# HGRN2 heads: the ones-product over the squared output behind three k tiles of the next slab

## Chip, cores and metric

The kernel runs on one core of a Trainium2 chip. The metric is the time on the device in microseconds; the times shown are medians of several runs of the same program. All times inside the program are read from one profiled execution, in microseconds from the start of its span.

## What is computed

One layer of a hybrid backbone (D = 1024) runs over 128 context tokens and 512 latent tokens, 640 in all: FFN 1, a mixer with a retention branch (4 heads) and an HGRN2 branch (8 heads), FFN 2. The part of the HGRN2 branch that the change is about:

```python
of2, sf2 = gla_scan(q, 1.0 - f_f, iv, jnp.log(f_f), s0_hg[:, 0])
ob2, sb2 = gla_scan(flip(q), flip(1.0 - f_b), flip(iv), flip(jnp.log(f_b)), s0_hg[:, 1])
o_hg = head_rms(of2 + flip(ob2)) * lp['hg_norm_w'].astype(f32).reshape(HG_HEADS, HG_DV)
o_hg = o_hg.reshape(B, L, HG_VW) * jax.nn.silu(hog.astype(f32))
# head_rms(x) = x * rsqrt(mean(x * x, axis=-1) + EPS), per head and token
```

## The kernel before

All activations lie transposed, features on the 128 partitions and the 640 tokens along the free dimension. A weight matrix is streamed as slabs of 128 output features: SP loads a slab of 512 KB into `raw` (three slots), it is split into a rounded high part `w_hi` and a rest `w_lo` (by GpSimd at L324 and L326, or by ScalarE at L333 and VectorE at L338 in the HGRN2 heads), and TensorE multiplies. `project` (L353) does one slab: 8 k tiles, each with three products (w_hi with h_hi, w_hi with h_lo, w_lo with h_hi) over two halves of 320 tokens, so 6 matmuls a k tile, all recorded at L348. The result is gathered in `acc[0]` or `acc[1]`; with `ks` a call does some of the k tiles only, and the waits (slab split, `acc` evacuated) stand only in front of k tile 0. The five slabs of an HGRN2 head (F, B, Q, O, V) use acc 0, 1, 0, 1, 0, and the six of a retention head acc 0, 1, 0, 1, 0, 1, so slab 4 of one HGRN2 head and slab 0 of the next share acc 0. ScalarE copies each slab out of `acc` into `pre` (`hg_evac`, L1024; `ret_evac`, L1396).

The HGRN2 heads are software-pipelined by hand. `hg_body_pe(pe, m, name, i)` (L1306) does on TensorE what is left of head m, interleaved with the slabs of head i = m + 1: the transposes of v (`hg_vt_pe`, L1252), eight score units (`hg_unit_pe`, L1265), transposes and products for the state (`hg_kt_pe`, `hg_kv_pe`), the output (`hg_out_pe`, L1292 and L1297, into mix 0), and at the end `hg_ss_pe` (L1300 to L1304): with a matrix of ones, into mix 1, it sums the squared output over the 128 features, for the root mean square. It waits for `hg_osq`. Seven bodies run in a loop (L1698), the eighth stands behind it and has retention slabs 0 to 4 in the place of the next head's.

On ScalarE `hg_act` (L1053) and `hg_start_act` (L1026) hold the order. At the end of a head: sigmoids and logarithms of the next head (L1043 to L1051), then

```python
            act.wait_ge(hg_o, m + 1)
            act.activation(o_sq[:], mix_r[0][:, 0:T], ACT.Square).then_inc(hg_osq, 1)
            next_evac(4)
...
            act.wait_ge(hg_ss, m + 1)
            act.activation(halves(o_sq[:]), mix_v[1], ACT.Ln, bias=eps[:, 0:1], scale=1.0 / HG_DV).then_inc(mixed[1], 1)
            act.wait_ge(mixed[1], Uses.hg[1] + HG1 * (m + 1))
            act.activation(o_rstd[:], o_sq[:], ACT.Exp, scale=-0.5).then_inc(hg_rstd, 1)
```

(L1090 to L1098), then the split L333 of the next head's slab 2, a wait for `hg_out`, the load of `s_in`, and the copy of the transposed v, `v_tok` ("hg_v" in the trace, L1059). VectorE (`hg_dve`, L1202) multiplies the output by weight and gate (L1240), makes the running sums of the next head (`hg_sums_dve`, L1184), and then o_hg = gated output times o_rstd (L1246), which signals `hg_out`. Behind the last head `ret_tables_load` (L1352) waits for `hg_out` and issues the loads of the rotation tables from ScalarE's queue; `ret_tables_act` and `ret_tables_dve` (L1374 to L1377) make decay matrices from them, and `ret_dve` rotates keys and queries (L1468 to L1473) for `ret_scores_pe` (L1538).

Of the kernel before, what the change touches and what calls it, by code (L numbers as in the profile page):

```python
# [36 lines left out]
KT = D_MODEL // P  # L37
# [6 lines left out]
HG_HEADS, HG_DK, HG_DV = 8, 128, 128  # L44
# [132 lines left out]
def build(nc, d):  # L177

    ctx = ExitStack()
    with ctx:  # L180
        def sb(name, shape, dt=F32, scope=ctx):
            return scope.enter_context(nc.sbuf_tensor(name, shape, dt))
# [6 lines left out]
        h_hi, h_lo = sb("h_hi", [P, KT, T + 2], F32R), sb("h_lo", [P, KT, T + 2], F32R)  # L189
# [163 lines left out]
        def project(pe, name, p, i, src_hi, src_lo, k_tiles=KT, ks=None, tiles_done=None):  # L353

            ks = ks or range(k_tiles)
            if ks[0] == 0:
                pe.wait_ge(split_done, ST.after(name, p, i))
                pe.wait_ge(evacuated[ST.phase[name][2][p]], ST.uses(name, p, i))  # L360
            for k in ks:
                if tiles_done:
                    pe.wait_ge(tiles_done[0], tiles_done[1] + k + 1)
                products(pe, name, p, k, src_hi, src_lo, k_tiles)
# [49 lines left out]
        class Uses:  # L414
# [3 lines left out]
            hg = [norm2[0], norm2[1] + 1]  # L418
            ret = [hg[0] + HG0 * HG_HEADS, hg[1] + HG1 * HG_HEADS]
# [3 lines left out]
        def mix_free(pe, g, n):  # L423

            pe.wait_ge(mixed[g], n)
# [492 lines left out]
        def u_base(f, c):  # L918
            return (f - 1) * (D_FF // P) + sum(FF_CHUNKS[:c])
# [380 lines left out]
        def hg_ss_pe(pe, m):  # L1300
            pe.wait_ge(hg_osq, m + 1)
            for b in range(2):
                last = pe.matmul(mix[1][:, b, 0:HT], ones[:], o_sq[:, b * HT:(b + 1) * HT], start=True, stop=True)
            last.then_inc(hg_ss, 1)  # L1304

        def hg_body_pe(pe, m, name, i):  # L1306

            def next_head(p, ks=None):
                project(pe, name, p, i, h_hi, h_lo, ks=ks)

            next_head(0)
            hg_vt_pe(pe, m)
            next_head(1, range(0, 2))
            hg_unit_pe(pe, m, 0)
            next_head(1, range(2, 5))
            hg_unit_pe(pe, m, 1)
            next_head(1, range(5, 8))
            next_head(2, range(0, 1))
            hg_unit_pe(pe, m, 2)
            next_head(2, range(1, 3))  # L1320
            hg_unit_pe(pe, m, 3)
            next_head(2, range(3, 6))
            hg_unit_pe(pe, m, 4)
            next_head(2, range(6, 8))
            next_head(3, range(0, 1))
            hg_unit_pe(pe, m, 5)
            next_head(3, range(1, 4))
            hg_unit_pe(pe, m, 6)
            next_head(3, range(4, 6))
            hg_unit_pe(pe, m, 7)  # L1330
            next_head(3, range(6, 8))
            next_head(4, range(0, 1))
            hg_kt_pe(pe, m)
            next_head(4, range(1, 3))
            hg_kv_pe(pe, m)
            next_head(4, range(3, 6))
            hg_out_pe(pe, m)
            next_head(4, range(6, 8))
            hg_ss_pe(pe, m)


# [338 lines left out]
        @block.tensor  # L1680
        def _(pe):
            pe.sem_inc(slab_done, CREDIT)
            pe.sem_inc(evacuated[0], 1)
            pe.sem_inc(evacuated[1], 1)
            pe.sem_inc(mixed[0], 1)
            pe.sem_inc(mixed[1], 1)
            pe.wait_ge(ones_set, 1)
            pe.wait_ge(silu_col_done, 1)
            mix_free(pe, 0, Uses.norm1[0])
            head_pe(pe)  # L1690
            for c in range(len(FF_CHUNKS)):
                ff_pe(pe, 1, c, u_base(1, c), Uses.norm2[1])

            pe.wait_ge(in_tab, 32)
            project_scaled(pe, "hg", 1, Uses.norm2[1])
            project(pe, "hg", 3, 0, h_hi, h_lo, tiles_done=(hlo_done, TILES[1, None]))
            project(pe, "hg", 4, 0, h_hi, h_lo)
            with pe.Fori(1, HG_HEADS) as h:  # L1698
                hg_body_pe(pe, h - 1, "hg", h)

            hg_body_pe(pe, HG_HEADS - 1, "ret", 0)
            project(pe, "ret", 5, 0, h_hi, h_lo)
            ret_vt_pe(pe, 0)
            with pe.Fori(1, RET_HEADS) as h:
                project(pe, "ret", 0, h, h_hi, h_lo)
                ret_rot_pe(pe, h - 1)
                project(pe, "ret", 1, h, h_hi, h_lo)
                ret_scores_pe(pe, h - 1)
                project(pe, "ret", 2, h, h_hi, h_lo)
                ret_kv_pe(pe, h - 1)  # L1710
                project(pe, "ret", 3, h, h_hi, h_lo)
                ret_out_pe(pe, h - 1)
                project(pe, "ret", 4, h, h_hi, h_lo)
                ret_ss_pe(pe, h - 1)
                project(pe, "ret", 5, h, h_hi, h_lo)
                ret_vt_pe(pe, h)
            m = RET_HEADS - 1

            project(pe, "gpre", 0, 0, h_hi, h_lo)
            ret_rot_pe(pe, m)  # L1720
            project(pe, "gpre", 1, 0, h_hi, h_lo, ks=range(0, 5))
            ret_scores_pe(pe, m)
            project(pe, "gpre", 1, 0, h_hi, h_lo, ks=range(5, 8))
            ret_kv_pe(pe, m)
            project(pe, "gpre", 2, 0, h_hi, h_lo)
            ret_out_pe(pe, m)
            project(pe, "gpre", 3, 0, h_hi, h_lo, ks=range(0, 4))
            ret_ss_pe(pe, m)
            project(pe, "gpre", 3, 0, h_hi, h_lo, ks=range(4, 8))
            project(pe, "gmid", 0, 0, hg_hi, hg_lo, tiles_done=(part_lo, 0))  # L1730
            project(pe, "gmid", 1, 0, ret_hi, ret_lo, tiles_done=(part_lo, KT))
            project(pe, "gmid", 2, 0, h_hi, h_lo)
            project(pe, "gmid", 3, 0, h_hi, h_lo)
            with pe.Fori(1, KT - 2) as n:
                project(pe, "gmid", 0, n, hg_hi, hg_lo)
                project(pe, "gmid", 1, n, ret_hi, ret_lo)
                project(pe, "gmid", 2, n, h_hi, h_lo)
                project(pe, "gmid", 3, n, h_hi, h_lo)
            for n in range(2):
                project(pe, "gend", 2 * n, 0, hg_hi, hg_lo)  # L1740
                project(pe, "gend", 2 * n + 1, 0, ret_hi, ret_lo)
            for k in range(KT):
                project(pe, "wo", k % 4, k // 4, h_hi, h_lo, tiles_done=(part_lo, 2 * KT) if k == 0 else None)
            for c in range(len(FF_CHUNKS)):
                ff_pe(pe, 2, c, u_base(2, c), Uses.norm4[1])
            norm_pe(pe, 3, 1, Uses.norm4[1])
# [203 lines left out]
```

## Time and profile before

| | |
|---|---|
| median of 3 runs | 2011.21 us (2010.11 to 2014.35) |
| profiled execution, its own time | 2018.18 us |
| its span, first to last instruction | 2016.4 us |
| TensorE busy (matmul) | 1959.9 us, 97% of the span |
| VectorE / ScalarE / GpSimd busy | 1057.9 / 513.5 / 751.4 us |
| HGRN2 heads in the trace | about 640 to 1030 us |

Busy time of TensorE is from modelled ends, so it says that the engine has work nearly always, not how long a matmul takes by itself; start times are the better measure. A timeline row gives start, duration, engine, line and tile; in brackets stands idle time in front of it and what released it.

### The profile page before, as it was taken

The page shows a single profiled execution, that of the slowest core. Times are in us where ns is not written, and L with a number is a line of the kernel's source. Part 1 is how long each engine was busy: PE and PEld are TensorE (multiplying, and loading weights), DVE is VectorE, ACT ScalarE, POOL GpSimd, SP SyncE. Part 2 cuts the span into 40 slices and gives each one's busy share as a digit, 9 for nine tenths or more (in the row PEclk, how much of TensorE's full clock was granted, in tenths as well). Part 3 has the DMA queues.
Part 4 walks back from the last instruction along what each step waited for, and adds up shares of the span by engine and source line. Part 5 has one row for each costly group of instructions (what it writes and reads, how often), then busy time and mean ns, then how long its engine had stood idle before and what let it go on. Part 6 is the DMA issues. An engine that isn't in the chain of part 4 may idle for free.

```text
span 2016.4 us, 33682 instructions
## 1 busy us (share of the span) xinstructions
PE 1959.9 (97%) x13180; PEld 1936.9 (96%) x13180; DVE 1057.9 (52%) x1547; ACT 513.5 (25%) x751; POOL 751.4 (37%) x398
## 2 busy tenths in 40 slices
PE   8998999999989999999999999999999999999998
PEld 8998999999988999999999999999999999999997
DVE  1588787678657888888842333301348321221124
ACT  1311110010346655566642113200123101100111
POOL 2266665655520000000032332454543455455552
PEclk9799999999999999999999999999999999999999
DMA  7243443443221111111131121122222222121222
GB/s 286 74 167 126 151 141 136 157 146 125 74 65 56 55 57 47 57 57 47 48 91 63 49 70 53 63 65 81 74 73 65 82 85 84 62 84 63 83 67 79
DMA packets 53642, 176.80 MB, mean 88 GB/s; under 512 B 6976, under 2 KB 11840, under 8 KB 53184
## 3 DMA queue, kind: packets, MB, share of 16 engines
q1 hardware_dynamic: 48816, 170.06, 25.2%
q10 hardware_dynamic: 4752, 5.69, 0.9%
q8 instruction: 54, 0.88, 0.2%
q14 instruction: 20, 0.16, 0.0%
HBM read 171.00 MB, written 4.72 MB: 87 GB/s over the span
## 4 chain that ended last, share of the span: by engine, by line
PE 83%; DVE 8%; ACT 4%; issue 4%; DMA 0%; ACTq 0%; DVEq 0%; POOL 0%; SPq 0%; POOLq 0%
PE acc L348 72%; PE mix L1265 4%; PE mix L455 3%; DVE h_lo L605 1%; DVE ada_prod L478 1%; DVE x_norm L585 1%; PE mix L547 1%; PE mix L1569 1%; PE mix L1553 1%; DVE hg_bf L1192 1%; DVE hg_pb L1192 1%; ACT L1045 1%; ACT L1028 1%; PE mix L1564 0%; PE acc L381 0%
## 5 line engine op out<-in xcount | busy, mean ns | idle before, releaser
L324 POOL TENSOR_SCALAR w_hi<-raw 128x1024 fp32r<-128x1024 f32 x197 | 246.5, 1251 | 1224.5 <-PE acc L348 1098.7
L348 PE MATMUL acc<-h_hi,w_hi 128*128 128x320 f32 x2704 | 638.0, 317 | 11.7 <-DVE h_lo L605 10.9
L348 PE MATMUL acc<-h_hi,w_lo 128*128 128x320 f32 x2704 | 621.9, 311 | 0.0
L348 PE MATMUL acc<-h_lo,w_hi 128*128 128x320 f32 x2704 | 621.3, 311 | 0.0
L326 POOL TENSOR_TENSOR w_lo<-raw,w_hi 128x1024 fp32r<-128x1024 f32 x197 | 507.1, 2574 | 16.4
L348 PEld LDWEIGHTS acc<-h_hi,w_hi 128*128 128x128 f32 x2704 | 455.5, 191 | 15.9 <-DVE h_lo L605 7.8
L348 PEld LDWEIGHTS acc<-h_lo,w_hi 128*128 128x128 f32 x2704 | 458.7, 190 | 0.0
L348 PEld LDWEIGHTS acc<-h_hi,w_lo 128*128 128x128 f32 x2704 | 458.1, 190 | 0.0
L478 DVE CUSTOM_DVE_ANT_0 ada_prod<-ada_raw,c_row 128x1024 f32<-128x1024 f32 x112 | 219.1, 1991 | 0.8
L348 PE MATMUL acc<-u_hi,w_hi 128*128 128x320 f32 x704 | 165.5, 313 | 8.0 <-DVE x L625 7.3
L890 DVE TENSOR_TENSOR u_full<-gate_a,acc 128x640 f32<-128x640 f32 x42 | 34.5, 821 | 252.1 <-PE acc L348 252.1
L348 PE MATMUL acc<-u_lo,w_hi 128*128 128x320 f32 x704 | 164.9, 312 | 0.0
L348 PE MATMUL acc<-u_hi,w_lo 128*128 128x320 f32 x704 | 164.7, 312 | 0.0
L625 DVE SCALAR_TENSOR_TENSOR x<-acc,mod,x 128x128 f32<-128x128 f32 (+2 forms) x168 | 63.4, 433 | 171.8 <-PE acc L348 171.7
L348 PEld LDWEIGHTS acc<-u_hi,w_hi 128*128 128x128 f32 x704 | 119.8, 191 | 9.6 <-issue 8.0
L892 DVE TENSOR_TENSOR u_lo<-u_full,u_hi 128x640 f32 x42 | 101.9, 2426 | 44.2 <-ACT u_hi L880 44.2
L878 ACT ACTIVATE gate_a<-acc 128x640 f32<-128x640 f32 x42 | 29.7, 706 | 362.4 <-PE acc L348 362.4
L348 PEld LDWEIGHTS acc<-u_lo,w_hi 128*128 128x128 f32 x704 | 120.1, 190 | 0.1
L348 PEld LDWEIGHTS acc<-u_hi,w_lo 128*128 128x128 f32 x704 | 120.1, 190 | 0.0
L880 ACT ACTIVATE u_hi<-u_full 128x640 f32 x42 | 31.1, 740 | 298.1 <-DVE u_full L890 298.1
L1589 DVE TENSOR_TENSOR sig_buf<-sig_buf,acc 128x640 f32<-128x640 f32 x16 | 13.1, 819 | 142.0 <-PE acc L348 142.0
L1265 PE MATMUL mix<-hg_qlev,hg_klev 128*128 128x128 f32 x560 | 72.7, 277 | 2.6 <-DVE hg_qlev L1138 2.6
(245 smaller groups left out, 2120.9 us busy)
## 6 DMA issues: line engine op xcount, KB each, us to landing
raw<-w_dram SPq DMA_DIRECT2D x240, 512.0 KB, 3.7
ada_raw<-ada_dram SPq DMA_DIRECT2D x56, 512.0 KB, 4.4
ada_pe<-ada_pe_dram SPq DMA_DIRECT2D x16, 512.0 KB, 13.8
x<-x_dram SPq DMA_DIRECT2D x2, 1280.0 KB, 12.1
y_dram<-x SPq DMA_DIRECT2D x16, 160.0 KB, 1.9
c_row<-in_c_dram SPq DMA_DIRECT2D x1, 1024.0 KB, 17.6
hg_sin<-s_hg_dram ACTq DMA_DIRECT2D x8, 128.0 KB, 2.0
out_hg_dram<-hg_sfin ACTq DMA_DIRECT2D x8, 128.0 KB, 1.7
```

The lines of the kernel that those rows point to most:

```text
L324: pool.tensor_scalar(w_hi[:, slot, :], raw[:, slot, :], 1.0, 1.0, ALU.mult, ALU.mult).then_inc(hi_done, 1)
L326: pool.tensor_tensor(w_lo[:, slot, :], raw[:, slot, :], w_hi[:, slot, :].bitcast(F32), ALU.subtract).then_inc(split_done, 1)
L348: last = pe.matmul(acc[g][:, b, 0:HT], w[:, s, k * P:(k + 1) * P], tile[:, b * HT:(b + 1) * HT], start=(k == 0 and n == 0), stop=(k == k_t ...
L455: last = pe.matmul(head_mod[:, part, tile, :], ada_pe[:, m, k * P:(k + 1) * P], c_col[:, k, :], start=(k == 0), stop=(k == KT - 1))
L478: last = dve.tensor_tensor_reduce(out=ada_prod[:, e, :], in0=ada_raw[:, s, :], in1=c_row[:, e, :], scale=1.0, scalar=0.0, op0=ALU.mult, op ...
L625: last = dve.scalar_tensor_tensor(out=x[:, tile, lo:hi], in0=src, scalar=mod[:, part, tile, e:e + 1], in1=x[:, tile, lo:hi], op0=ALU.mult, ...
L878: act.activation(halves(gate_a[:]), acc_v[0], ACT.Silu).then_inc(evacuated[0], 1)
L880: act.activation(u_hi[:, j, 0:T], u_full[:], ACT.Copy).then_inc(uhi_done, 1)
L890: dve.tensor_tensor(halves(u_full[:]), halves(gate_a[:]), acc_v[1], ALU.mult).then_inc(evacuated[1], 1)
L892: dve.tensor_tensor(u_lo[:, j, 0:T], u_full[:], u_hi[:, j, 0:T].bitcast(F32), ALU.subtract).then_inc(ulo_done, 1)
L1192: last = dve.tensor_tensor_scan(out, ones[:], g[:, c * P:(c + 1) * P], 0.0, ALU.mult, ALU.add)
L1265: last = pe.matmul(mix_r[g][:, cols], ks[:, cols], qs[:, cols], start=True, stop=True)
```

## The change

In `hg_body_pe` the first three k tiles (SS_AT = 3) of the slab that follows are issued before `hg_ss_pe`; the body then begins slab 0 with k tile 3. The first body's share stands in front of the loop. Behind the last head the slab that follows is retention slab 5. No other engine's program changes.

```diff
--- before.py
+++ after.py
@@ -1303,12 +1303,14 @@
                 last = pe.matmul(mix[1][:, b, 0:HT], ones[:], o_sq[:, b * HT:(b + 1) * HT], start=True, stop=True)
             last.then_inc(hg_ss, 1)
 
-        def hg_body_pe(pe, m, name, i):
+        SS_AT = 3
+
+        def hg_body_pe(pe, m, name, i, following):
 
             def next_head(p, ks=None):
                 project(pe, name, p, i, h_hi, h_lo, ks=ks)
 
-            next_head(0)
+            next_head(0, range(SS_AT, KT))
             hg_vt_pe(pe, m)
             next_head(1, range(0, 2))
             hg_unit_pe(pe, m, 0)
@@ -1336,6 +1338,7 @@
             next_head(4, range(3, 6))
             hg_out_pe(pe, m)
             next_head(4, range(6, 8))
+            project(pe, *following, h_hi, h_lo, ks=range(0, SS_AT))
             hg_ss_pe(pe, m)
 
 
@@ -1695,11 +1698,12 @@
             project_scaled(pe, "hg", 1, Uses.norm2[1])
             project(pe, "hg", 3, 0, h_hi, h_lo, tiles_done=(hlo_done, TILES[1, None]))
             project(pe, "hg", 4, 0, h_hi, h_lo)
+            project(pe, "hg", 0, 1, h_hi, h_lo, ks=range(0, SS_AT))
             with pe.Fori(1, HG_HEADS) as h:
-                hg_body_pe(pe, h - 1, "hg", h)
-
-            hg_body_pe(pe, HG_HEADS - 1, "ret", 0)
-            project(pe, "ret", 5, 0, h_hi, h_lo)
+                hg_body_pe(pe, h - 1, "hg", h, ("hg", 0, h + 1))
+
+            hg_body_pe(pe, HG_HEADS - 1, "ret", 0, ("ret", 5, 0))
+            project(pe, "ret", 5, 0, h_hi, h_lo, ks=range(SS_AT, KT))
             ret_vt_pe(pe, 0)
             with pe.Fori(1, RET_HEADS) as h:
                 project(pe, "ret", 0, h, h_hi, h_lo)
```

The end of a looped body on TensorE, before the change (L348 is a slab's matmul, L1303 the ones-product, L1698 the loop's branch):

```order
L348 MATMUL acc<-h_hi,w_lo 128x320 x2
L348 MATMUL acc<-h_hi,w_hi 128x320 x2
L348 MATMUL acc<-h_lo,w_hi 128x320 x2
L348 MATMUL acc<-h_hi,w_lo 128x320 x2
L1303 MATMUL mix<-hg_osquare,ones 128x320 [waits hg_osq]
L1303 MATMUL mix<-hg_osquare,ones 128x320
L1698 REGISTER_ALU
L1698 COMPARE_AND_BRANCH
L348 MATMUL acc<-h_hi,w_hi 128x320 [waits acc_evacuated0,split_done]
L348 MATMUL acc<-h_hi,w_hi 128x320
```

and with it:

```order
L360 ISA [waits split_done]
L348 MATMUL acc<-h_hi,w_hi 128x320 [waits acc_evacuated0]
L348 MATMUL acc<-h_hi,w_hi 128x320
L348 MATMUL acc<-h_lo,w_hi 128x320 x2
L348 MATMUL acc<-h_hi,w_lo 128x320 x2
L348 MATMUL acc<-h_hi,w_hi 128x320 x2
L348 MATMUL acc<-h_lo,w_hi 128x320 x2
L348 MATMUL acc<-h_hi,w_lo 128x320 x2
L348 MATMUL acc<-h_hi,w_hi 128x320 x2
L348 MATMUL acc<-h_lo,w_hi 128x320 x2
L348 MATMUL acc<-h_hi,w_lo 128x320 x2
L1303 MATMUL mix<-hg_osquare,ones 128x320 [waits hg_osq]
```

The wait on the evacuation of acc 0 now stands in front of the one on the Square, and 18 matmuls between them. Behind the last head, before the change:

```order
L348 MATMUL acc<-h_hi,w_lo 128x320 x2
L1303 MATMUL mix<-hg_osquare,ones 128x320 [waits hg_osq]
L1303 MATMUL mix<-hg_osquare,ones 128x320
L348 MATMUL acc<-h_hi,w_hi 128x320 [waits acc_evacuated1,split_done]
L348 MATMUL acc<-h_hi,w_hi 128x320
```

and with it:

```order
L348 MATMUL acc<-h_hi,w_lo 128x320 x2
L348 MATMUL acc<-h_hi,w_hi 128x320 [waits acc_evacuated1,split_done]
L348 MATMUL acc<-h_hi,w_hi 128x320
L348 MATMUL acc<-h_lo,w_hi 128x320 x2
L348 MATMUL acc<-h_hi,w_lo 128x320 x2
L348 MATMUL acc<-h_hi,w_hi 128x320 x2
L348 MATMUL acc<-h_lo,w_hi 128x320 x2
L348 MATMUL acc<-h_hi,w_lo 128x320 x2
L348 MATMUL acc<-h_hi,w_hi 128x320 x2
L348 MATMUL acc<-h_lo,w_hi 128x320 x2
L348 MATMUL acc<-h_hi,w_lo 128x320 x2
L1303 MATMUL mix<-hg_osquare,ones 128x320 [waits hg_osq]
```

The same move, but the slab that follows waits for acc 1.

## Rows read from the trace of the kernel before

**Rows 1.** Waits of TensorE in 640:1035: us in total, times, longest.
```profile
PE mix L1303 <- ACT hg_osquare L1091: 10.9, 7, 1.6
```
**Rows 2.** Timeline, ScalarE, end of a looped head: start, duration, instruction, [idle before].
```profile
706.70 0.72 ACT L1051 ACTIVATE hg_kb<-hg_kb 128x640 f32<-128x640 f32 x1
707.32 0.68 ACT L1091 ACTIVATE hg_osquare<-mix 128x640 f32<-128x640 f32 x1
707.91 0.69 ACT L1024 ACTIVATE pre<-acc 128x640 f32<-128x640 f32 x1
709.44 0.79 ACT L1096 ACTIVATE hg_osquare<-mix,eps 128x640 f32<-128x640 f32 x1 [0.84 <-PE mix L1303]
...
718.13 0.70 ACT L1059 ACTIVATE hg_v<-mix 128x640 f32<-128x640 f32 x1 [6.18 <-DVE o_hg L1246]
```
**Rows 3.** Timeline, TensorE, the same stretch.
```profile
706.05 0.46 PE L348 MATMUL acc<-h_hi,w_lo 128*128 128x320 f32 x2
708.06 1.34 PE L1303 MATMUL mix<-hg_osquare,ones 128*128 128x320 f32 x4 [1.55 <-ACT hg_osquare L1091]
709.00 0.70 PE L348 MATMUL acc<-h_hi,w_hi 128*128 128x320 f32 x2
709.53 0.45 PE L348 MATMUL acc<-h_lo,w_hi 128*128 128x320 f32 x2
...
716.33 0.71 PE L1252 MATMUL mix<-ident,pre 128*128 128x128 f32 x5
...
718.35 0.46 PE L348 MATMUL acc<-h_hi,w_lo 128*128 128x320 f32 x2
718.89 1.38 PE L1265 MATMUL mix<-hg_q,hg_ksum 128*128 128x128 f32 x10
...
722.77 1.27 PE L1265 MATMUL mix<-hg_qlev,hg_klev 128*128 128x128 f32 x10
...
761.89 1.34 PE L1303 MATMUL mix<-hg_osquare,ones 128*128 128x320 f32 x4 [1.57 <-ACT hg_osquare L1091]
```
**Rows 4.** Timeline, VectorE, the same stretch.
```profile
716.65 0.82 DVE L1246 TENSOR_TENSOR o_hg<-hg_ogated,hg_orstd 128x640 f32 x1
```
**Rows 5.** Timeline, TensorE, last head and start of the retention heads.
```profile
1029.05 1.24 PE L1303 MATMUL mix<-hg_osquare,ones 128*128 128x320 f32 x4
...
1060.07 2.50 PE L1538 MATMUL mix<-ret_rot 128*128 128x128 f32 x10 [5.22 <-DVE ret_rot L1473]
```
**Rows 6.** Timeline, ScalarE, last head.
```profile
1030.22 1.28 ACT L1094 ACT_TABLE_LOAD   x1
1031.51 0.80 ACT L1096 ACTIVATE hg_osquare<-mix,eps 128x640 f32<-128x640 f32 x1
...
1034.66 0.34 ACTq L1358 DMA_DIRECT2D cos<-cos_dram  x1
```
**Rows 7.** Timeline, VectorE, last head and retention set-up.
```profile
1033.18 1.44 DVE L1246 TENSOR_TENSOR o_hg<-hg_ogated,hg_orstd 128x640 f32<-128x640 f32 x1 [4.03 <-ACT hg_orstd L1098]
1044.17 0.29 DVE L1374 TENSOR_TENSOR ret_tmp<-ret_tmp 128x128 f32<-128x128 f32 x1 [9.54 <-ACT ret_tmp L1369]
...
1057.19 2.75 DVE L1473 TENSOR_TENSOR ret_rot<-ret_rot,ret_tmp 128x640 f32<-128x640 f32 x1
```
**Rows 8.** Timeline, GpSimd, the same stretch.
```profile
1034.04 2.85 POOL L326 TENSOR_TENSOR w_lo<-raw,w_hi 128x1024 fp32r<-128x1024 f32 x1
...
1047.03 2.38 POOL L326 TENSOR_TENSOR w_lo<-raw,w_hi 128x1024 fp32r<-128x1024 f32 x1
...
1056.47 2.79 POOL L326 TENSOR_TENSOR w_lo<-raw,w_hi 128x1024 fp32r<-128x1024 f32 x1
```
**Rows 9.** Stretches of 2 us behind L1538: busy times, PEclk, DMA share, GB/s.
```profile
1060.00:1062.00 2.00, 1.93 (x9) 1.94 (x10) 1.29 (x2) 1.27 (x2) 0.00 (x0) 0.50 0.76 231
...
1066.00:1068.00 2.00, 2.00 (x16) 2.00 (x15) 0.00 (x0) 0.00 (x0) 0.00 (x0) 1.00 0.00 0
```

## The prediction

> **What bounds the kernel now.** I read the waits of TensorE over the eight HGRN2 heads first. In that whole stretch one wait stands out: the ones-product L1303 waits for ScalarE's Square L1091, 10.9 us in seven places, 1.6 us at most [rows 1]. That is what the change aims at, so the next question is what ends this wait, and what is queued behind it. The timeline of ScalarE at the end of one looped head [rows 2] answers both. ScalarE comes to the Square without a gap (L1051 starts at 706.70, the Square at 707.32): the Square is not late because its input is late, it is late because ScalarE is busy. And directly behind the Square, from 707.91 to 708.60, stands L1024, the copy of slab 4 out of acc0. The timeline of TensorE [rows 3] shows its side: the last matmuls of slab 4 start at 706.05, L1303 starts at 708.06 (1.55 us idle), and the first matmuls of the next head's slab 0 start at 709.00. Slab 0 writes acc0 too, so it needs L1024; that wait is there in the code, and costs nothing now because the ones-product lies on top of it.
>
> The second thing to see is the next meeting of the engines. Unit 0 (L1265) could start one step of 0.30 us after the pair at 718.35, at 718.65, but starts at 718.89 [rows 3]: it waits for hg_v, the copy L1059 that ends at 718.83 [rows 2], and that copy waits for VectorE's o_hg L1246 at 716.65 [rows 4]. So TensorE has 0.24 us of slack there. VectorE's run up to that point starts at the Square, not at the ones-product.
>
> **Three k tiles ahead of the ones-product, heads 1 to 7.** The step of two matmuls is (716.33 - 709.53) / 23 = 0.296 us [rows 3], so three k tiles are 9 steps, 2.66 us. No matmul is added or removed. Before, TensorE resumes 0.06 us behind the Square (708.00 to 708.06). Now the first instruction behind slab 4 waits for acc0, that is for L1024: it resumes at 708.60 + 0.06 = 708.66. The three k tiles don't run under the wait, they run behind a longer one; the loss is 0.60 us. The Square is long done when L1303 comes, at about 708.66 + 2.66 = 711.3, so L1303 no longer waits. An unwaited one takes 1.24 us in the last head [rows 5] where a waited one takes 1.34 [rows 3]; the first matmuls of slab 0 now carry that 0.10, which is even.
>
> How much is given back? TensorE would reach unit 0 at 718.65 + 0.60 = 719.25, past the 718.83 of hg_v, so the 0.24 of waiting is gone. Unit 0 also falls from the 1.38 us of the waited one to the 1.27 us of unit 1 [rows 3], 0.11 less. Net: 0.60 - 0.24 - 0.11 = 0.25 us a head, 7 x 0.25 = **1.8 us**. From there to the next Square I find no wait of TensorE [rows 1] that could take it up, and ScalarE's run up to the Square starts from TensorE's transposes, so it moves along.
>
> Who else is behind L1303? ScalarE's Ln L1096 starts 1.38 us behind the start of L1303 (708.06 to 709.44), so now at about 712.7; the Exp behind it is done some 1.6 us later, 714.3, and VectorE asks for it at 716.65 [rows 4]: 2.3 us to spare. Ln also releases mix1, wanted by unit 1 at 722.77. The w_hi split behind it on ScalarE has until its wait for hg_out before L1059 at 718.13. SP's loads wait for the low half of that split, which VectorE makes only after L1246, so they don't move, and GpSimd has no split in these heads. I cost all of this at nothing; if the cover of 2.3 us were gone, each further microsecond would go straight onto hg_v.
>
> **The last head.** What follows there is ret slab 5, which writes acc1, so it meets no evacuation, and the Square isn't waited for either: nothing to win on TensorE. But L1303 moves from 1029.05 [rows 5] to 1031.71. Before, Ln started at 1031.51, right at the end of a table load (1030.22 + 1.28) [rows 6]; now it starts 1.28 us behind L1303 (1.38 less the 0.10 above), 1032.99: 1.48 us late. So o_hg comes to VectorE at 1033.18 + 1.48 = 1034.66 [rows 7]. At 1034.04 GpSimd began a w_lo subtraction [rows 8]. The pair at 1056.47 and 1057.19 shows what this does: GpSimd ends at 1059.26, the VectorE addition stands 2.75 us and ends 0.68 us after it, at 1059.94. A w_lo of 2.38 us, as the one at 1047.03, ends at 1036.42; o_hg then ends at 1037.1 instead of 1034.62, **2.5 us** later. The row of o_hg itself (1.44 us at 1033.18 against 0.82 in the loop, rows 4 and 7) would alone suggest a mild overlap and a delay of 1.5 us. The Trainium skill ("SBUF — State Buffer", section "SBUF: two separate sides") says that VectorE with two SBUF inputs and GpSimd exclude each other for the whole instruction, which is the 2.5 us, where shared bandwidth would leave 1.5 us; by it the sum is 4.3 us, without it 3.3.
>
> Behind o_hg hangs the retention set-up: ScalarE issues the table loads at 1034.66 [rows 6], the tables release L1374 at 1044.17, and the chain of VectorE ends with L1473 at 1059.94 [rows 7], which releases L1538 at 1060.07 after 5.22 us of idle TensorE [rows 5]. As TensorE stands there already, a delay of o_hg goes through in full. On the way the chain meets GpSimd's subtractions at 1047.03 and 1056.47 [rows 8], whose place follows TensorE. Moved by 2.5 us, L1374 comes at 46.67, just ahead of the first, and the rotations still lie over the second: as many collisions as before. One collision less or more changes the term by 2.75 - 0.82 = 1.9 us: bounds 0.6 and 4.4 us. The granted clock is 0.50 of full, the 1.2 GHz level, right after this stand and 1.00 six microseconds later [rows 9]; a stand of 7.7 us should be followed by a like stretch, plus or minus 1 us.
>
> **Sum.** 1.8 + 2.5 = 4.3 us. Against the profiled execution that is 2018.18 + 4.3 = 2022.5 us (span 2016.4 + 4.3 = 2020.7); it lies 7 us above the median of the runs, and none of my terms depends on that difference. Against the median: 2011.2 + 4.3 = **2015.5 us**.
>
> **Rivals.**
> (a) *The last head hides it.* If Ln, the Exp and the tables find 2.5 us of slack I didn't see, only the heads count: +1.8, 2013.0 us. Against it: the 5.22 us stand of TensorE at L1538. 15%.
> (b) *The port is met less often.* o_hg gets past GpSimd or a later collision falls away: 1.8 + 0.6 to 1.5, 2013.6 to 2014.5 us. 12%.
> (c) *Nothing is given back at unit 0*, or a collision is added: 7 x 0.60 + 2.5 = 6.7, up to 4.2 + 4.4 = 8.6: 2017.9 to 2019.8 us. For it: hg_v would have to move with TensorE; against it: its chain starts at the Square. 15%.
> (d) *The wait is really covered, faster.* If slab 0 could start at 706.3, right behind slab 4, its 2.66 us would cover the whole 1.55 us in seven heads: -10.9 + 2.5 = -8.4, 2002.8 us. It decides at L1024: the copy out of acc0 would have to be over 2.3 us before its 708.60. As it is an instruction behind the Square on the same engine, I give this 5%.
> (e) *The move isn't one in the program.* The order of instructions shows it made on TensorE, with the wait on acc0 in front. 3%, no change.
>
> **How the numbers follow.** The forecast has the remaining 50%, with a range of its own from 3.3 to 6 us. About 0.2%, 4.0 us, is what a measurement of this kernel tells from no change. Three quarters of the forecast's 50% lie above it: 0.37 + 0.15 of (c) = 0.52 slower. Same: 0.13 + 0.15 + 0.12 + 0.03 = 0.43. Faster: 0.05. The range leaves out (d) and the far end of (c) and reaches just below (a): 2012.3 to 2019.5 us.
>
> **What would show it.** Right: the wait of TensorE for the Square gone; in its place, in seven heads, a wait of about 2.1 us in front of L348 for the copy L1024; L1303 unwaited, 2.66 us behind; unit 0 without a wait for hg_v; the head's period up from 53.83 us (708.06 to 761.89, rows 3) by 0.25; in the last head L1096 waiting for L1303, o_hg about 2.5 us long behind GpSimd's w_lo, and L1538 waiting some 7.7 us instead of 5.22. Wrong: idle time in front of slab 0 shorter than 1.5 us, which is (d), or a wait at L1538 of 5 us still, which is (a).

## The result, and the profile of the changed kernel

The changed kernel takes 2022.03 us (median of 5 runs, 2020.14 to 2022.36) where the kernel before takes 2014.26 us (5 runs on the same chip, 2010.11 to 2014.80). The ratio is 1.0043 with a 95% interval of 1.0031 to 1.0056, on its mean 8.7 us more. It is slower, as forecast, but by twice the 4.3 us of the sum, and the time lies above the range (2012.3 to 2019.5 us). Part of the distance in the time itself is the base: the forecast stood on a median of 2011.21 us from three runs, and with two runs more it is 2014.26. The difference of 8.7 us is what has to be explained.

The profiled execution of the changed kernel took 2020.14 us (span 2018.4), only 2 us more than that of before. This pair understates the change: the first Square of the heads starts at 649.63 in the one and at 653.48 in the other, so 3.9 us of start-up, which the change doesn't touch, lie between them. Stretches from one Square to the next (a head's period) are the measure below. (Behind line 1306 the lines of the changed kernel stand 2 or 3 higher: L1541 is the L1538 of before, L1476 its L1473, L1377 its L1374.)

The waits of TensorE in 640:1070 (us in total, times, longest):

```profile
PE acc L348 <- ACT pre L1024: 15.0, 7, 2.2
PE mix L1541 <- DVE ret_rot L1476: 6.6, 1, 6.6
```

The first takes the place of [rows 1], L1303 for the Square, 10.9 us. The wait was not removed, it was moved and lengthened, by 4.1 us. The timeline of TensorE in the first looped head and at the second one's end is to be held against [rows 3]:

```profile
650.95 0.56 PE L348 MATMUL acc<-h_hi,w_hi 128*128 128x320 f32 x2 [2.14 <-ACT pre L1024]
...
653.73 1.24 PE L1303 MATMUL mix<-hg_osquare,ones 128*128 128x320 f32 x4
...
659.24 0.71 PE L1252 MATMUL mix<-ident,pre 128*128 128x128 f32 x5
...
661.56 1.28 PE L1265 MATMUL mix<-hg_q,hg_ksum 128*128 128x128 f32 x10
...
705.06 0.90 PE L348 MATMUL acc<-h_hi,w_hi 128*128 128x320 f32 x2 [2.16 <-ACT pre L1024]
705.76 0.73 PE L348 MATMUL acc<-h_lo,w_hi 128*128 128x320 f32 x2
```

L1303 comes 2.78 us behind the first matmul of slab 0, no longer waited for, and unit 0 takes 1.28 us instead of 1.38. The last two rows are the surprise. The same pair of matmuls (h_lo,w_hi) that takes 0.45 us at 709.53 in [rows 3] takes 0.73 us here, and the first pair 0.90 instead of 0.56. The timeline of ScalarE:

```profile
649.63 0.68 ACT L1091 ACTIVATE hg_osquare<-mix 128x640 f32<-128x640 f32 x1
650.21 0.69 ACT L1024 ACTIVATE pre<-acc 128x640 f32<-128x640 f32 x1
...
655.01 0.79 ACT L1096 ACTIVATE hg_osquare<-mix,eps 128x640 f32<-128x640 f32 x1 [4.11 <-PE mix L1303]
...
660.45 0.71 ACT L1059 ACTIVATE hg_v<-mix 128x640 f32<-128x640 f32 x1 [2.92 <-PE mix L1252]
...
703.73 0.69 ACT L1091 ACTIVATE hg_osquare<-mix 128x640 f32<-128x640 f32 x1
...
759.30 0.68 ACT L1091 ACTIVATE hg_osquare<-mix 128x640 f32<-128x640 f32 x1
```

The Square and the copy L1024 stand as they did, one behind the other, and TensorE starts 0.05 us behind the copy. The copy of hg_v now waits for TensorE's transposes, no longer for VectorE's o_hg: the 0.24 us of slack is used up, as said. The periods are what was not said: from Square to Square 54.10 us (649.63 to 703.73), then 55.57 (703.73 to 759.30). The seven are 54.10, 55.57, 54.07, 54.10, 55.61, 54.10 and, into the last head, 51.51; before they were 53.84, 53.83, 53.82, 53.81, 53.83, 53.82 and 51.05. Five heads lose about 0.3 us (0.46 into the last head), two lose 1.8. What sets those two apart is in the stretches of 2 us at their stands (us, busy and count of PE, PEld, DVE, ACT, POOL, then PEclk, DMA share, GB/s):

```profile
704.00:706.00 2.00, 0.94 (x3) 0.94 (x4) 1.26 (x2) 1.00 (x2) 0.00 (x0) 0.74 0.00 0
706.00:708.00 2.00, 2.00 (x9) 2.00 (x9) 2.00 (x7) 0.00 (x0) 0.00 (x0) 0.50 0.00 0
708.00:710.00 2.00, 2.00 (x12) 1.84 (x11) 1.88 (x7) 0.00 (x0) 0.00 (x0) 0.91 0.00 0
...
868.00:870.00 2.00, 1.21 (x4) 1.21 (x5) 1.53 (x2) 0.74 (x2) 0.00 (x0) 0.70 0.00 0
870.00:872.00 2.00, 2.00 (x9) 2.00 (x9) 2.00 (x7) 0.00 (x0) 0.00 (x0) 0.50 0.00 0
```

Right behind the stand of 2.16 us TensorE's granted clock falls from 1.00 to 0.50, the 1.2 GHz level, and stays there for some 3 us: 9 matmul records lie in 706:708, where the stretch at full clock in [rows 9] holds 16. I call this a fall of the clock. The three stretches are 2 x (0.26 + 0.50 + 0.09) = 1.7 us below full clock, and the head is 1.5 us longer than its neighbours. In the kernel before, with stands of 1.55 us, no stretch of 2 us from 640 to 1045 has less than 1.00; 1274 to 1280, outside the heads, is another matter and comes at the end.

The last head and the retention set-up, from the timelines of TensorE, ScalarE, VectorE and GpSimd together, in order of time (before: [rows 5 to 8]):

```profile
1031.43 1.28 ACT L1094 ACT_TABLE_LOAD   x1
1032.91 1.24 PE L1303 MATMUL mix<-hg_osquare,ones 128*128 128x320 f32 x4
1034.19 0.79 ACT L1096 ACTIVATE hg_osquare<-mix,eps 128x640 f32<-128x640 f32 x1 [1.48 <-PE mix L1303]
1035.22 2.39 POOL L326 TENSOR_TENSOR w_lo<-raw,w_hi 128x1024 fp32r<-128x1024 f32 x1
1035.86 2.44 DVE L1246 TENSOR_TENSOR o_hg<-hg_ogated,hg_orstd 128x640 f32<-128x640 f32 x1 [5.49 <-ACT hg_orstd L1098]
1038.33 0.34 ACTq L1361 DMA_DIRECT2D cos<-cos_dram  x1
1047.24 0.93 DVE L1377 TENSOR_TENSOR ret_tmp<-ret_tmp 128x128 f32<-128x128 f32 x1 [8.95 <-ACT ret_tmp L1372]
...
1062.61 2.50 PE L1541 MATMUL mix<-ret_rot 128*128 128x128 f32 x10 [6.58 <-DVE ret_rot L1476]
```

ScalarE waits 1.48 us for L1303; o_hg meets GpSimd's w_lo, stands 2.44 us and ends 0.69 us after it (1037.61 to 1038.30). L1541 waits 6.58 us instead of 5.22, not 7.7. So the trace itself holds 6 x 0.27 + 0.46 = 2.1 us of longer heads without the fall, 2 x 1.5 = 3.0 us of fallen clock and 1.4 us in the set-up: 6.5 us. It lies just inside the interval of the measured difference (6.2 to 11.3 us).

### The profile page after: what moved, and what is told of

It reads as the page before. It is cut to its first block, busy times and chain, and to the rows that moved or that the text cites. A ratio compares the mean times of both kernels' runs of the same rounds, so it can differ in the third digit from the quotient of the medians.

```text
span 2018.4 us, 33689 instructions
## 1 busy us (share of the span) xinstructions
PE 1956.6 (97%) x13180; PEld 1935.8 (96%) x13180; DVE 1059.0 (52%) x1547; ACT 513.2 (25%) x751; POOL 750.9 (37%) x398
## 4 chain that ended last, share of the span: by engine, by line
PE 86%; DVE 6%; ACT 4%; issue 2%; ACTq 0%; DMA 0%; POOL 0%; DVEq 0%; SPq 0%; POOLq 0%
PE acc L348 75%; PE mix L1265 4%; PE mix L455 2%; DVE h_lo L605 1%; DVE ada_prod L478 1%; DVE x_norm L585 1%; PE mix L1572 1%; PE mix L547 1%; PE mix L1556 1%; ACT L1045 1%; ACT L1028 1%; PE mix L1567 0%; PE acc L381 0%; PE mix L1303 0%; PE mix L1580 0%
## 5 line engine op out<-in xcount | busy, mean ns | idle before, releaser
L348 PE MATMUL acc<-h_hi,w_hi 128*128 128x320 f32 x2704 | 639.1, 318 | 26.8 <-ACT pre L1024 15.9
L348 PE MATMUL acc<-h_hi,w_lo 128*128 128x320 f32 x2704 | 622.3, 311 | 0.0
L348 PE MATMUL acc<-h_lo,w_hi 128*128 128x320 f32 x2704 | 622.1, 311 | 0.0
L348 PEld LDWEIGHTS acc<-h_hi,w_hi 128*128 128x128 f32 x2704 | 455.6, 191 | 32.8 <-ACT pre L1024 16.8
L348 PEld LDWEIGHTS acc<-h_lo,w_hi 128*128 128x128 f32 x2704 | 459.3, 191 | 0.0
L348 PEld LDWEIGHTS acc<-h_hi,w_lo 128*128 128x128 f32 x2704 | 458.7, 190 | 0.0
L348 PE MATMUL acc<-u_hi,w_hi 128*128 128x320 f32 x704 | 165.5, 313 | 8.1 <-DVE x L625 7.4
L348 PE MATMUL acc<-u_lo,w_hi 128*128 128x320 f32 x704 | 165.1, 312 | 0.0
L348 PE MATMUL acc<-u_hi,w_lo 128*128 128x320 f32 x704 | 164.8, 312 | 0.0
L348 PEld LDWEIGHTS acc<-u_hi,w_hi 128*128 128x128 f32 x704 | 119.9, 191 | 9.7 <-issue 8.1
L348 PEld LDWEIGHTS acc<-u_lo,w_hi 128*128 128x128 f32 x704 | 120.2, 191 | 0.1
L348 PEld LDWEIGHTS acc<-u_hi,w_lo 128*128 128x128 f32 x704 | 120.3, 190 | 0.0
L880 ACT ACTIVATE u_hi<-u_full 128x640 f32 x42 | 31.1, 740 | 298.0 <-DVE u_full L890 298.0
L1265 PE MATMUL mix<-hg_qlev,hg_klev 128*128 128x128 f32 x560 | 72.7, 277 | 2.6 <-DVE hg_qlev L1138 2.6
```

The source lines that it names most:

```text
L348: last = pe.matmul(acc[g][:, b, 0:HT], w[:, s, k * P:(k + 1) * P], tile[:, b * HT:(b + 1) * HT], start=(k == 0 and n == 0), stop=(k == k_t ...
L880: act.activation(u_hi[:, j, 0:T], u_full[:], ACT.Copy).then_inc(uhi_done, 1)
L1265: last = pe.matmul(mix_r[g][:, cols], ks[:, cols], qs[:, cols], start=True, stop=True)
```

## The experiments

The theory they try: (A) what the looped heads lose is the stand behind the copy of acc0, of which a small part is net delay and a larger one the fall of the clock that its new length brings; (B) the rival, that the move of the matmuls or of L1303 itself costs it, by other waits; (C) for the last head, that o_hg's delay goes through in full. ("Theory 1" and "theory 2" in the expectations are numbered anew for each run.) Differences in us are means over the runs of this kernel less the mean of before on the same chip. "Below full clock" is (1 - mean clock) x span, averaged over the runs; for the kernel before it is 26.7 to 27.3 us, from stretches outside the heads.

### e1 and e2: one half of the change each

e1 moves the matmuls in the seven looped heads alone, e2 in the last one alone. e1, against the changed kernel:

```
+            if following:
+                project(pe, *following, h_hi, h_lo, ks=range(0, SS_AT))
...
-            hg_body_pe(pe, HG_HEADS - 1, "ret", 0, ("ret", 5, 0))
-            project(pe, "ret", 5, 0, h_hi, h_lo, ks=range(SS_AT, KT))
+            hg_body_pe(pe, HG_HEADS - 1, "ret", 0, None)
+            project(pe, "ret", 5, 0, h_hi, h_lo)
```

> The move in the seven looped heads only; the last head keeps its old order. Theory 1 (most of the loss is in the looped heads: 0.27 us a head for the exposed copy out of acc0, and on top a fall of TensorE's granted clock behind the stand of 2.15 us in some heads, 1.5 us each): 1.9 us plus 1.5 to 6 us of clock, 3.4 to 8 us over before, with stretches at a granted clock of 0.50 behind some of the seven waits. Theory 2 (the clock does nothing, what is missing lies in the last head and the retention set-up): 1.9 us over before, no more.

e2, against the kernel before (`following` is given by the last call alone):

```
+            if following:
+                project(pe, *following, h_hi, h_lo, ks=range(0, 3))
             hg_ss_pe(pe, m)
...
+            hg_body_pe(pe, HG_HEADS - 1, "ret", 0, ("ret", 5, 0))
+            project(pe, "ret", 5, 0, h_hi, h_lo, ks=range(3, KT))
```

> The move behind the last head only; the looped heads keep their old order. Theory 1: o_hg of the last head ends about 2.5 us later behind GpSimd's w_lo, the wait at the retention scores L1538 grows by 1.4 to 2.5 us, and the time by as much. Theory 2: 5 us or more over before. If the delay were hidden: within 1 us of before.

e1: ratio 1.0022 (1.0009 to 1.0035), +5.1 us, with 30.8 us below full clock against 26.8. e2: 1.0012 (0.9999 to 1.0026), +2.0 us, 27.5 against 26.8. Waits of TensorE in e1:

```profile
PE acc L348 <- ACT pre L1024: 15.0, 7, 2.2
PE mix L1542 <- DVE ret_rot L1477: 5.2, 1, 5.2
```

and the stand of the second head, with the stretch behind it:

```profile
706.00:708.00 2.00, 0.00 (x0) 0.00 (x0) 0.33 (x1) 2.00 (x4) 0.00 (x0) 1.00 0.00 0
708.00:710.00 2.00, 1.89 (x7) 1.89 (x8) 1.88 (x4) 0.06 (x1) 0.00 (x0) 0.50 0.00 0
```

and in e2:

```profile
PE mix L1303 <- ACT hg_osquare L1091: 10.9, 7, 1.6
PE mix L1540 <- DVE ret_rot L1475: 6.6, 1, 6.6
```

Both means are where theory 1 put them (3.4 to 8, and 1.4 to 2.5 us), though e2's interval reaches just below no change. The halves add up to 5.1 + 2.0 = 7.1 us. The longer wait and two falls of the clock come with the looped part, the 6.6 us at the retention heads with the last one. That speaks against (C): 6.6 - 5.2 = 1.4 us, where 2.5 was forecast. It is no accident of one profile: in all six kernels with three tiles moved behind the last head (the changed one, e2, e3, e6, e7, e12) this wait is 6.6 us, and in six without (before, e1, e4, e5, e8, e11) it is 5.2.

### e4: the same stand without the move

The kernel before, with ScalarE's two instructions exchanged in the looped heads, so that TensorE waits as long, but before L1303, and no matmul is moved:

```
             act.wait_ge(hg_o, m + 1)
+            if h is not None:
+                next_evac(4)
             act.activation(o_sq[:], mix_r[0][:, 0:T], ACT.Square).then_inc(hg_osq, 1)
-            next_evac(4)
+            if h is None:
+                next_evac(4)
```

> The kernel before, no move, but ScalarE copies slab 4 out of acc0 ahead of the Square in the looped heads, so TensorE stands 2.15 us instead of 1.55 in front of the ones-product. VectorE's chain to hg_v starts 0.6 us later too, so nothing is given back: 7 x 0.6 = 4.2 us. Theory 1 (the length of the stand lets the clock fall, whatever instruction waits): some heads show a granted clock of 0.50 behind it, 1.5 us each, 5.7 to 10 us over before. Theory 2 (the fall belongs to the move, not to the length of the stand; or there is none): 4.2 us, no stretch under 1.00 in the looped heads.

Measured 1.0032 (1.0019 to 1.0044), +7.0 us, 29.6 us below full clock. Its wait stands first:

```profile
PE mix L1306 <- ACT hg_osquare L1093: 15.0, 7, 2.2
```

Then two of its stretches, behind the stands of the second and the sixth looped head:

```profile
708.00:710.00 2.00, 2.00 (x14) 1.88 (x13) 1.88 (x6) 1.46 (x3) 0.00 (x0) 1.00 0.00 0
...
926.00:928.00 2.00, 2.00 (x7) 1.58 (x6) 2.00 (x6) 0.66 (x1) 0.00 (x0) 0.50 0.00 0
```

Behind the second stand the clock is kept, behind the sixth it falls (and behind the first, at 652). Periods 55.71, 54.44, 54.42, 54.40, 54.41, 55.65: the plain ones are 0.6 us longer than before (here the Square, and with it o_hg, is late too, so nothing is given back), the two with a fall 1.8 to 1.9, so that a fall costs 1.2 to 1.3 us here. With the matmuls where they were, a stand of 2.15 us does what it does in the changed kernel. That is against (B) and for (A).

### e3 and e12: the same move, the stand filled

The changed kernel, with seven matmuls in front of slab 0, into the bank mix1, which L1303 overwrites, so that their sums are never read:

```
             next_head(4, range(6, 8))
+            if not isinstance(m, int):
+                for _ in range(7):
+                    pe.matmul(mix[1][:, 0, 0:P], ident[:], ones[:], start=True, stop=True)
             project(pe, *following, h_hi, h_lo, ks=range(0, SS_AT))
```

> The changed kernel, with seven matmuls of a 128x128 f32 tile (1.5 us in all, their sums are never read) in front of the wait for the copy out of acc0 in the looped heads, so that TensorE stands some 0.6 us there instead of 2.15 and nothing else moves. Theory 1 (clock): no granted clock under 1.00 in the looped heads, 1.9 us for the heads and 1.4 to 2.5 us for the last head stay: 3.3 to 4.4 us over before, 3 to 5 us under the changed kernel. Theory 2 (no clock effect): as the changed kernel, 7 to 9 us over before.

> The changed kernel with the stand in the looped heads filled by seven matmuls, once more. Clock theory: the mean granted clock of its runs is that of before (time below full clock within 1 us), and it is 3.3 us over before; the first timing gave 5.4 us with an interval of 3.2 to 7.6, so a second value under 4.5 us would say that this was spread, a second one over 5 us that the trace of the filled kernel misses some 2 us.

e3 measured 1.0027 (1.0016 to 1.0038), +5.3 us; e12, the same kernel on another chip, 1.0022 (1.0009 to 1.0036), +4.5 us. Below full clock: 27.6 against 26.8 and 27.1 against 26.7. The wait in e12:

```profile
PE acc L348 <- ACT pre L1024: 4.1, 7, 0.6
```

and a stretch behind its second stand:

```profile
706.00:708.00 2.00, 2.00 (x16) 2.00 (x15) 2.00 (x6) 0.00 (x0) 0.00 (x0) 1.00 0.00 0
```

The fillers gain nothing of the wait itself; all of e3's periods are 54.1 us, as the unfallen ones of the changed kernel. But the idle stand is 0.6 us, no stretch in the heads is below 1.00, and the time is about 4 us less than that of the changed kernel. By the trace they should cost 2.1 + 1.4 = 3.5 us against before. Both intervals hold that, both means lie over it (by 1.8 and 1.0 us), and 4.5 us is just the value below which e12's expectation would have called it spread; where the rest would be I can't show. Nor is the gain of 4 us measured side by side: it compares 5.3 and 4.5 us with the 8.7 and 9.2 us of the changed kernel on other chips. On e3's own chip e1 and e2 add up to 7.1 us, 1.8 above e3. There the lost clock is the clearer sign: 4.7 us more than before in e1 and e2 together, 0.8 in e3.

### e7: how often the clock falls

The changed kernel once more, unaltered, with more runs.

> The changed kernel once more, beside the kernel before on this chip. What the traces show adds up to 1.9 us (heads) + 1.4 us (last head) + 1.5 us for each fall of the granted clock, two of them so far: 6.3 us over before. If that is all, the ratio is near 1.003; if the 8.7 us of the first comparison repeats, with both ends of the interval above 1.0035, something else costs some 2 us that no trace has shown.

Measured 1.0040 (1.0026 to 1.0053) over 12 runs, +9.2 us, and 33.3 us below full clock against 27.0. Three stretches of its profiled execution, each just behind a stand:

```profile
656.00:658.00 2.00, 2.00 (x12) 2.00 (x11) 1.95 (x5) 0.00 (x0) 0.00 (x0) 0.66 0.00 0
710.00:712.00 2.00, 0.88 (x4) 0.88 (x4) 1.19 (x2) 1.07 (x2) 0.00 (x0) 0.81 0.00 0
874.00:876.00 2.00, 1.06 (x4) 1.06 (x5) 1.38 (x2) 0.89 (x2) 0.00 (x0) 0.77 0.00 0
```

Three falls here (heads 1, 2 and 5, periods 55.63, 55.62 and 55.61, the others 54.1), two in the first profile. Over the runs 6.3 us more lie below full clock. As one fall holds 1.7 us of it and costs 1.5, that is 3.7 falls a run and 5.5 us, or 3.3 falls and 4.9 us if 0.7 us of the lost clock belongs to the last head, as in e2 (estimates from the runs' mean clocks, not counts; e1's 4.0 us make 2.3 falls in the same way). The mean repeats the 8.7 us, but the interval (5.2 to 10.7 us) also holds the 6.3 us of the expectation, so it doesn't prove that something is missing from the traces. The Trainium skill ("TensorE: Matmul & The Clock Gate", section "A second HAM failure mode: psum-queue depth-cycling") describes a kernel in which frequent short idle times between groups of matmuls make the clock alternate between its two levels. The trace agrees in kind (0.74, 0.50, 0.91 around the second stand of the first profile); the section gives no length of an idle time and no price.

### e8: one k tile instead of three

```
-        SS_AT = 3
+        SS_AT = 1
```

> The changed kernel with one k tile in front of the ones-product instead of three. If the loss of the looped heads sits in front of k tile 0 (the wait for the copy out of acc0), the number of k tiles behind it is nothing to it: the stand stays 2.15 us, the heads cost 0.27 us each and the clock falls in some of them. In the last head one tile is 0.89 us, less than the 1.18 us between the end of the ones-product and the end of ScalarE's table load, so L1538's wait is 5.2 us again: 1.9 + 3 = 4.9 us over before. If the loss grew with the k tiles, 0.09 us a head: under 2 us with the clock untouched.

```profile
PE acc L348 <- ACT pre L1024: 15.1, 7, 2.2
PE mix L1541 <- DVE ret_rot L1476: 5.2, 1, 5.2
```

1.0032 (1.0016 to 1.0047), +6.6 us; 31.1 us below full clock, three falls in the profile. In the looped heads the number of tiles doesn't matter: the first matmul of slab 0 is the one that waits. In the last head one tile (0.9 us) delays nothing that counts, and the 5.2 us stand is that of before. This is e1 by another way, +6.6 beside its +5.1, where 4.9 was expected.

### e9 and e11: two k tiles in the last head alone

The kernel of e2 with `range(0, 2)` and `range(2, KT)`.

> Two k tiles in front of the ones-product behind the last head only; looped heads as before. The ones-product comes 1.77 us later, 0.6 us more than ScalarE's table load hides, so o_hg is issued 0.6 us later. Theory 1 (VectorE stands until GpSimd's w_hi instruction is over, and then runs): o_hg ends where it did, its record some 0.8 us long instead of 1.44, L1538 waits 5.2 us, no loss. Theory 2 (the two engines share and both slow down): o_hg ends 0.6 us later, L1538 waits 5.8 us.

> Two k tiles in front of the ones-product behind the last head only, now timed. The single look showed o_hg ending where it did and a set-up that met GpSimd once less, with a wait of 1.4 us at the retention scores instead of 5.2 and no fall of the clock behind it. If the chain of the set-up does this in most executions: 3.8 us less stand and some 2.5 us less of slow clock, 5 to 7 us under before. If it was luck in where the table loads landed: within 1 us of before, with a wait near 5.2 us in this profile.

e9, a single execution, took 2003.62 us, 11 below the median of before. Its o_hg and its first product of the retention heads:

```profile
1027.08 0.83 DVE L1246 TENSOR_TENSOR o_hg<-hg_ogated,hg_orstd 128x640 f32<-128x640 f32 x1 [4.61 <-ACT hg_orstd L1098]
...
1049.58 1.38 PE L1540 MATMUL mix<-ret_rot 128*128 128x128 f32 x10 [1.43 <-DVE ret_rot L1475]
```

It looked like a way past GpSimd: o_hg runs in 0.83 us just ahead of a w_lo, and TensorE stands 1.43 us instead of 5.22, with no slow clock behind. Its o_hg also ends where it did, 7.12 us behind the Square (7.14 before), though it was issued 0.6 us later: theory 1, VectorE stands until GpSimd's instruction is over. Timed with 12 runs (e11) it is 0.9995 (0.9981 to 1.0008), -1.5 us, no difference that can be told. e11's profile says why:

```profile
1040.63 0.29 DVE L1376 TENSOR_TENSOR ret_tmp<-ret_tmp 128x128 f32<-128x128 f32 x1 [9.52 <-ACT ret_tmp L1371]
...
1056.57 2.50 PE L1540 MATMUL mix<-ret_rot 128*128 128x128 f32 x10 [5.22 <-DVE ret_rot L1475]
```

The wait for the tables is 9.52 us here and 8.96 in e9. Those 0.57 us of the tables' way in let the set-up chain meet GpSimd once more, and together that is 3.8 us at L1540. The two profiled executions lie 10.5 us apart; 3.2 us of it are there before the last head's Square, where the two kernels are the same as before, and 3.6 behind L1540, where e11's clock falls and e9's doesn't. One execution would have told the wrong story.

### e5 and e6: move the Square instead

The first two answers say that ScalarE's order is what makes TensorE wait. e5 leaves TensorE as before and moves ScalarE's Square up, behind the table load of the next head's logarithms, with the copy of slab 4 between the two kinds of logarithms (`square` holds the two lines of the Square, moved as they are); the last head keeps its order:

```
             act.preload_act_table_set("natural_log_exp_and_others")
+            if before_ln:
+                before_ln()
             for n, g in enumerate((g_f, g_b)):
...
+            if between_ln:
+                between_ln()
             act.wait_ge(hg_qk, N_QK * h + 1)
...
-                hg_start_act(act, h)
+                hg_start_act(act, h, square, lambda: next_evac(4))
```

> The kernel before, no move, but in the looped heads ScalarE does the Square right behind its second table load, ahead of the logarithms of the gates, and the copy out of acc0 between those and the logarithms of the keys. If what ends both waits is ScalarE's order, as the explanation says, the Square ends some 2 to 2.6 us earlier, TensorE's stand of 1.55 us in front of the ones-product is gone, the copy out of acc0 is done under the ones-product, and unit 0 no longer waits for hg_v: 7 x (1.55 + 0.24 + 0.11) = 13 us under before, 1998 us. Rival (the logarithms of the keys, now later, hold VectorE's running sums, or hg_o comes too late for the Square): less than 5 us under before, or none, with a new wait of VectorE for hg_kf or of ScalarE for L1297.

e6 is e5 with the change of this case on top.

> The changed kernel with the same earlier Square. The three k tiles in front of the ones-product still need acc0, whose copy can't start before slab 4 ends: a stand of about 1 us a head comes back, and the last head pays its 1.4 to 2.5 us: 7 to 10 us over the kernel with the earlier Square alone. If the move were harmless once the Square is early: within 1 us of it plus the last head's part.

e5: 0.9933 (0.9918 to 0.9948), -13.7 us over 6 runs, where 13 was expected. TensorE has no wait left in the heads, and a period is 51.94 us, 1.89 less. ScalarE and TensorE in the second head:

```profile
695.84 0.70 ACT L1092 ACTIVATE hg_osquare<-mix 128x640 f32<-128x640 f32 x1 [0.17 <-PE mix L1305]
...
697.41 1.24 PE L1311 MATMUL mix<-hg_osquare,ones 128*128 128x320 f32 x4
697.88 0.69 ACT L1024 ACTIVATE pre<-acc 128x640 f32<-128x640 f32 x1
```

The Square now follows its input at once and is done 0.87 us before the ones-product wants it; the copy L1024 ends at 698.57, under L1303's place (L1311 here). On this base the change meets nothing it could win and still has its wait:

```profile
PE acc L348 <- ACT pre L1024: 7.4, 7, 1.1
```

e6 is 0.9984 (0.9974 to 0.9994), 10.1 us slower than e5: 7 x (53.00 - 51.94) = 7.4 in the heads and 1.4 in the last one make 8.8. There is no fall of the clock behind these stands of 1.1 us, which fits (A).

### e10: the last head too

e5, and in the last head the root and reciprocal of the norm (Ln and Exp) come before the copy of ret slab 4, so that a second change of ScalarE's table isn't needed:

```
             if h is None:
                 square()
-                next_evac(4)
-            if h is None:
-                act.preload_act_table_set("natural_log_exp_and_others")
             act.wait_ge(hg_ss, m + 1)
...
             act.activation(o_rstd[:], o_sq[:], ACT.Exp, scale=-0.5).then_inc(hg_rstd, 1)
+            if h is None:
+                next_evac(4)
```

> The kernel with the earlier Square, and in the last head ScalarE does Ln and Exp before the copy of ret slab 4, which needs no second change of tables. Ln comes some 1.2 us earlier; with GpSimd's instruction in the way o_hg ends some 1 us earlier, L1538 waits 4.0 to 4.5 us instead of 5.2, and the time is 1 us under the kernel with the earlier Square (2 us with the shorter set-up); ratio to before 0.993. If a collision with GpSimd comes in further down, it is the same as that kernel.

0.9903 (0.9885 to 0.9922), -18.6 us, 1995.33 us: the fastest of all, below both kernels. VectorE in its last head:

```profile
1015.81 1.62 DVE L1253 TENSOR_TENSOR o_hg<-hg_ogated,hg_orstd 128x640 f32<-128x640 f32 x1 [2.84 <-ACT hg_orstd L1103]
```

o_hg starts 4.52 us behind the Square (at 1011.29) instead of 5.70, still ends 0.68 us after a w_lo, and is done 6.14 us behind the Square instead of 7.14. The whole stand of 5.22 us is gone: between 640 and 1070 the trace has no wait of TensorE at all. Counted from the Square, the first product of the retention heads starts after 27.21 us, in e5 after 32.59, 5.4 us later. Of this 1.0 is the earlier end of o_hg, 1.9 the shorter wait for the tables behind it (8.35 against 10.29 us), and 2.4 come from meeting GpSimd once instead of twice. The edit also takes two of ScalarE's four table loads out of this stretch, and their share in the 1.9 us was not separated from where the tables of the rotation land. The gain over e5 is 4.9 us, more than the 1 to 2 us expected; all five runs lie between 1993.90 and 1995.93, so it isn't the luck of one execution as in e9.

## Why the prediction was half right

**Right, the mechanism.** The wait for acc0 in seven heads (forecast some 2.1 us, measured 2.14 to 2.16), L1303 unwaited behind it (2.66 forecast, 2.78 measured), the copy of hg_v waiting for TensorE, the Ln chain in the loop without cost, and a net loss per head of 0.25 us: 0.27 in the heads where the clock stays. Rival (d), that the moved matmuls cover the wait, fell for the reason given: the copy out of acc0 stands behind the Square.

**Right, the exclusion of VectorE and GpSimd.** Ln came 1.48 us late as worked out, and o_hg's end moved from 7.14 to 9.61 us behind the Square: 2.47 for 2.5. Shared bandwidth would have given 1.5. The 1.44 us of o_hg's row in the kernel before, which by the prediction would alone suggest a mild overlap, is the same thing: GpSimd's w_hi, until 1033.95, was in the way, and o_hg ends 0.67 us behind it.

```profile
1032.90 1.05 POOL L324 TENSOR_SCALAR w_hi<-raw 128x1024 fp32r<-128x1024 f32 x1
```

The Trainium skill ("SBUF — State Buffer", section "SBUF: two separate sides") says that the two engines exclude each other for a whole instruction. The trace agrees in both kernels: o_hg ends 0.67 us behind the w_hi in the one and 0.69 us behind the w_lo in the other.

**A size off, the last head.** I let the 2.5 us go through in full to L1538, "as many collisions as before". Of it 1.1 came back: from o_hg's end to the first product of the retention heads 24.31 us instead of 25.45, 0.6 in the first wait for the tables (8.95 against 9.54, [rows 7]) and 0.5 in where the rest of the set-up met GpSimd (0.3 in the decay matrices, 0.2 in the rotations). The wait grew by 1.36 us, inside the bounds of 0.6 and 4.4, and by as much in each of the six profiles with three tiles. e9 beside e11 shows how far the landing of the tables can move it all the same. The "plus or minus 1 us" of clock behind L1538 held: from 1040 to 1070 both kernels are 3.4 us below full clock. Some 0.5 us of the 1.4 comes back behind L1538: from the last Square to the end of the span the changed kernel, e2, e3, e7 and e12 take 989.6 us on average, before, e1, e4, e8 and e11 988.8.

**Wrong, the step that failed.** The granted clock in the looped heads was put at nothing, without a reason. "Plus or minus 1 us" was all that I gave the clock, and only behind L1538, where a fall was already in the rows. The same question had to be asked of the looped heads: seven stands grow from 1.55 to 2.15 us; does the clock stay? The runs showed in its place falls behind some of these stands, 1.5 us each: two or three of seven in a profile (12 of 35 in the changed kernel, e1, e4, e7 and e8, two of them in e4 where no matmul is moved), and 4.9 to 5.5 us a run by e7's mean clocks.

[rows 9] showed a clock of 0.50 behind a stand of 5.22 us, and the heads 1.00 behind seven stands of 1.55. I took nothing from between, but the trace of the kernel before has it, outside the heads. One place, with the two stretches behind it:

```profile
1275.84 0.53 PE L348 MATMUL acc<-ret_hi,w_hi 128*128 128x320 f32 x2 [1.86 <-DVE ret_lo L1462]
...
1276.00:1278.00 2.00, 2.00 (x12) 2.00 (x12) 2.00 (x4) 0.00 (x0) 0.00 (x0) 0.79 0.00 0
1278.00:1280.00 2.00, 2.00 (x10) 2.00 (x9) 2.00 (x3) 0.00 (x0) 0.00 (x0) 0.50 0.00 0
```

Behind this stand of 1.86 us the clock falls, and so it does behind those of 2.63 us (L1265, at 612), 3.00 and 3.37 us (L348, at 583 and 1566). A stand of 2.15 us was therefore not outside what had been seen: the term had to be bounded between nothing and seven falls. A fall like the one at 1276 holds 2 x (0.21 + 0.50 + 0.14) = 1.7 us below full clock, so the upper bound was some 10 us, and the range would have held the result.

The 14 profiles together say how well the length of a stand tells what follows:

| stand of TensorE | clock falls behind it |
|---|---|
| up to 1.6 us | never (28 of 1.55 us, and the shorter ones) |
| 1.85 us, one place in the retention part | 13 of 14 |
| 2.15 us, the looped heads | 12 of 35 |
| 2.63 us, one place ahead of the loop | 6 of 14 |
| 3.0 us and more | always |

The length alone doesn't decide: stands of 1.85 us are followed by a fall far oftener than those of 2.15. What does is open.

The sum with the terms as measured: 2.1 for the heads, 0.9 to 1.4 for the last one, 4.9 to 5.5 for the clock, 7.9 to 9.0 us, beside 8.7 and 9.2 of the two measurements. The first two are read from a trace; the third rests on the mean clocks of the runs, with its cause shown by e3, e4 and e12. With the 12 falls in 35 that the profiles show the clock would be 3.6 us and the sum 6.6 to 7.1, which the intervals hold too. Open are also the 1 to 2 us by which e3 and e12 lie over their traces.

## What to carry to other kernels

Before moving work in front of a wait, look what its releasing engine does next: if the moved work needs the instruction behind the awaited one, it waits longer, not less. Here the cure was on the releasing engine (the Square issued when its input was ready, -13.7 us, and with the last head -18.6), not on the waiting one. And where an edit lengthens a stand of TensorE that repeats, bound what the clock does behind it, for the time that the lost clock takes can be larger than the lengthening. The trace of the kernel before may hold stands of that length elsewhere, with their price behind them.

## What I had not expected of the hardware

- A stand of TensorE of 2.15 us in an otherwise full loop is followed, in some heads and not in others, by about 3 us at the 1.2 GHz level; 1.5 us each. Stands of 1.55 us never were (seven in each of four profiles), while stands of 1.85 us at another place nearly always were (13 of 14).
- A difference of 0.57 us in when the tables are in changes the wait at the first retention product by 3.8 us (e9, e11), through one meeting more of VectorE and GpSimd.
- With o_hg issued 1.2 us earlier and two table loads of ScalarE fewer, a 5.22 us stand disappeared entirely (e10): 1.0 us directly, the rest through the tables and one meeting less with GpSimd.
